# Second key buffers, smaller gate-weight loads, joined head-pair borders and one expert fewer rewritten, in an encoder block

## The diff under test

Keys get a second buffer, so those of a pair are loaded one pair ahead. Queries keep one buffer for pairs 0, 1, 2 and 4; pair 3 has its own, in half of the values of the second head group, whose half of a head pair is no longer needed then (these values are now laid out by head pair), and pair 5 has its own where gate weights stood. Gate weights from the fourth on are loaded by 256 columns, so that half of the weight memory is free for keys. The borders have 8, 8, 2 and 2 gate tiles, and the other steps take 108 tiles in their first 73. The last block of a head pair of neighbourhood attention and the first of the next form one of 8 rows. Nine experts are rewritten instead of ten: expert 2 is now read as float32. The pacing counter goes to 4.4 instead of 3.8 before neighbourhood attention and takes every second group, not every third, in it.

```diff
-PRE = [1, 2, 3, 4, 6, 7, 9, 10, 12, 14]
+PRE = [1, 3, 4, 6, 7, 9, 10, 12, 14]
...
+        wgt = ring_at("wgt", M_W, 2, [128, 8, CW], BF16)
...
+        N_WP = 8
+        def load_wgt(e, ci):
+            e.wait_ge(b_mm, chunk_end[13 if ci < 18 else ci - 2])
+            col0 = chunks[ci][1]
+            e.dma_start(out=wgt[ci % 2][:], in_=win_d[:, col0:col0 + CW].rearrange("(c p) n -> p c n", p=128)).then_inc(wgt_ld[ci % 2], 16)
...
-                    load_wpair(e, ci // 2 + 1)
+                    if ci // 2 + 1 < N_WP:
+                        load_wpair(e, ci // 2 + 1)
+                    else:
+                        load_wgt(e, 2 * N_WP)
+                        load_wgt(e, 2 * N_WP + 1)
...
-                    if due >= 3.8:
-                        due -= 3.8
+                    if due >= 4.4:
+                        due -= 4.4
...
-        qD = [at("qD0", M_S, [128, S], BF16), at("qD1", M_W, [128, S], BF16)]
-        kD = [at("kD0", M_S + 8 * K, [128, S], BF16), at("kD1", M_W + 8 * K, [128, S], BF16)]
+        qa, qb, qc = at("qa", M_S, [128, S], BF16), at("qb", M_V1, [128, S], BF16), at("qc", M_W, [128, S], BF16)
+        ka, kb = at("ka", M_S + 8 * K, [128, S], BF16), at("kb", M_W + 8 * K, [128, S], BF16)
+        qD = [qa, qa, qa, qb, qa, qc]
+        kD = [ka, kb, ka, kb, ka, kb]
...
+        GAP = {0: 8, 1: 8, 2: 2, 3: 2}
         for pi in range(5):
             gs = []
             for k in range(16):
-                n_c += 1
                 if k == 15 and pi < 4:
-                    m_ = 8
+                    m_ = GAP[pi]
                 else:
-                    m_ = 2 if n_c * 23 % 80 < 23 else 1
+                    n_c += 1
+                    m_ = 108 * n_c // 73 - 108 * (n_c - 1) // 73
...
+                    if n == GS + 16:
+                        e.wait_ge(b_mm, GS + 16)
+                        C_load_k(e, 1)
                     if n == NB - 1:
                         e.wait_ge(b_mm, NB)
-                        C_load_pair(e, 5)
+                        C_load_q(e, 5)
                         D_load_pair(e, 0)
...
-                if kind == 's' and i + 1 in end_c.values() and i + 1 < NF:
-                    C_load_pair(e, (i + 1) // 16)
+                if kind == 's' and i == 15:
+                    e.wait_ge(c_s, 16)
+                    C_load_q(e, 1)
+                    C_load_k(e, 2)
+                if kind == 's' and i == 31:
+                    e.wait_ge(c_s, 32)
+                    C_load_q(e, 2)
+                    C_load_k(e, 3)
+                if kind == 's' and i == 34:
+                    e.wait_ge(c_win, 16)
+                    C_load_q(e, 3)
+                if kind == 's' and i == 47:
+                    e.wait_ge(c_s, 48)
+                    C_load_q(e, 4)
+                    C_load_k(e, 4)
+                if kind == 's' and i == 63:
+                    e.wait_ge(c_s, 64)
+                    C_load_k(e, 5)
...
-                if due >= 3.8:
-                    due -= 3.8
+                if due >= 4.4 and not (c_at < 32 and c_at % 16 >= 14):
+                    due -= 4.4
...
-        NBLK = 4 * 9
+        NBLK = 4 * 8 + 1
-        def na_low(i):
-            return (0, 4, 0) if i == 0 else (0, 7, 1)
+        def na_low(hp, i):
+            return (0, 4, 4 if hp else 0) if i == 0 else (0, 7, 1)
...
-            for k in range(4, NGD, 3):
+            for k in range(4, NGD, 2):
                 e.wait_ge(d_s, k)
                 convert_next(e, 1)
...
-                    D_pv(e, n, na_high(i), hp * 9 + i + 1, fresh=True, first=(m == 0), last=(m == 3 and i == 7))
+                    D_pv(e, n, na_high(i), hp * 8 + i + 1, fresh=True, first=(m == 0), last=(n == NGD - 1))
```

More of the change, by code:

```diff
@@ L249, in build_program @@
         hT = at("hT", M_HT, [128, 8, S], BF16)
-        Vg = [at("Vg%d" % g, (M_V0, M_V1)[g], [128, 32, 256], BF16) for g in range(2)]
+        V1 = at("V1", M_V0, [128, 32, 256], BF16)
+        V4 = at("V4", M_V1, [128, 2, 32, 128], BF16)
         V16 = at("V16", M_V2, [128, 2, 32, 128], BF16)
@@ L289, in build_program @@
         w_ld = sems("w_ld", 2)
+        wgt_ld = sems("wgt_ld", 2)
         b_mm = sem("b_mm")
@@ L392, in v_place @@
                 return vst[(n - VN0) // 4 % NVST][:, a % 4, :]
-            return V16[:, :, a, :] if ci == 2 else Vg[ci][:, a, :]
+            return V1[:, a, :] if ci == 0 else (V4, V16)[ci - 1][:, :, a, :]
         def v_bank(n):
             b_ = psA[n % 4][:, 0:CW]
-            return b_.rearrange("p (h c) -> p h c", h=2) if itemsB[n][1] == 2 else b_
+            return b_.rearrange("p (h c) -> p h c", h=2) if itemsB[n][1] in (1, 2) else b_
         def v_free(e, n):
@@ L437, in psA_free @@
                 e.wait_ge(b_nrm, nq[n])
+        N_WP = 8
[3 more added lines that the diff above has]
+            e.dma_start(out=wgt[ci % 2][:], in_=win_d[:, col0:col0 + CW].rearrange("(c p) n -> p c n", p=128)).then_inc(wgt_ld[ci % 2], 16)
         def wchunk(ci):
+            if ci >= 2 * N_WP:
+                return wgt[ci % 2][:]
             return wbf[ci // 2 % 2][:, :, (ci % 2) * CW:(ci % 2) * CW + CW]
@@ L444, in build_program @@
         c_w = [0, 0]
-        for pr in range((len(chunks) + 1) // 2):
+        for pr in range(N_WP):
             own = [ci for ci in (2 * pr, 2 * pr + 1) if ci < len(chunks)]
@@ L498, in B_mm_pe @@
             n, ci, kd, j, tb = itemsB[i]
-            if n == first_of[ci]:
+            if n == first_of[ci] and ci < 2 * N_WP:
                 e.wait_ge(w_ld[ci // 2 % 2], w_landed[ci])
+            elif n == first_of[ci]:
+                e.wait_ge(wgt_ld[ci % 2], 16 * ((ci - 2 * N_WP) // 2 + 1))
             g_ = n - GS
@@ L744, in B_sp @@
                         e.wait_ge(stg_st[k], 16 * qd_st[k])
-                    C_load_pair(e, 0)
+                    C_load_q(e, 0)
+                    C_load_k(e, 0)
         def B_store(e, n, dst, r0, tb):
@@ L773, in build_program @@
         ones64 = cstb[:, B_ONES:B_ONES + 64]
-        qd_ld = sems("qd_ld", 2)
+        qd_ld = sems("qd_ld", 6)
         c_s = sem("c_s")
@@ L866, in build_program, with C_load_q, C_load_k @@
         order.append(('p', NC_ - 1))
-        def C_load_pair(e, pi):
+        def C_load_q(e, pi):
             g, hp = pairs[pi]
-            k_ = pi // 5
             row = (4 * g + 2 * hp) * 64
[L872 to L875, removed]
+            e.dma_start(out=qD[pi][:], in_=qkT_d[row:row + 128, :]).then_inc(qd_ld[pi], 16)
+        def C_load_k(e, pi):
+            g, hp = pairs[pi]
+            row = 768 + (4 * g + 2 * hp) * 64
+            e.dma_start(out=kD[pi][:], in_=qkT_d[row:row + 128, :]).then_inc(qd_ld[pi], 16)
         def BC_sp(e):
@@ L908, in C_score_pe @@
                 e.wait_ge(b_vdve, nv_dve[GS - 1])
-            if i in (NF, 0) or itemsC[i - 1][0] != pi:
-                e.wait_ge(qd_ld[k_], 32 if k_ else 32 * (pi + 1))
+            if i % 16 == 0:
+                e.wait_ge(qd_ld[pi], 32)
             if i == NF:
@@ L917, in C_score_pe @@
             sp_ = sps[1 if i < NF else i % 2]
-            q3 = qD[k_][:].rearrange("p (u r) -> p r u", r=d)
-            k3 = kD[k_][:].rearrange("p (u r) -> p r u", r=d)
+            q3 = qD[pi][:].rearrange("p (u r) -> p r u", r=d)
+            k3 = kD[pi][:].rearrange("p (u r) -> p r u", r=d)
             for a in range(2):
@@ L945, in C_pv_pe @@
                             lhsT = ones64
-                        elif g == 2:
-                            lhsT = V16[:, hp, r * nblk + 2 * jj + a, s_ * 64:s_ * 64 + 64]
+                        elif g:
+                            lhsT = (V4, V16)[g - 1][:, hp, r * nblk + 2 * jj + a, s_ * 64:s_ * 64 + 64]
                         else:
                             hc = (2 * hp + s_) * 64
-                            lhsT = Vg[g][:, r * nblk + 2 * jj + a, hc:hc + 64]
+                            lhsT = V1[:, r * nblk + 2 * jj + a, hc:hc + 64]
                         ins = e.matmul(bank[ps_, o:o + w], lhsT=lhsT, rhs=pt[n % 3][:, s_, f:f + w], start=first, stop=last)
@@ L1076, in BC_pool @@
         def BC_pool(e):
-            due = 0.0
+            due, c_at = 0.0, 0
             for (kind, i) in order:
+                if kind == 's':
+                    c_at = i
                 if kind == 'g':
                     n, ci, kd, j, tb = itemsB[i]
-                    if n == first_of[ci] and ci % 2 == 0 and ci // 2 + 1 < (len(chunks) + 1) // 2:
-                        load_wpair(e, ci // 2 + 1)
+                    if n == first_of[ci] and 2 * N_WP < ci + 0 and ci + 1 < len(chunks):
+                        load_wgt(e, ci + 1)
                 if kind == 'p' or kind == 's' and i >= NF:
@@ L1182, in D_pool @@
                 D_load_bias(e, h)
-            for k in range(4, NGD, 3):
+            for k in range(4, NGD, 2):
                 e.wait_ge(d_s, k)
                 convert_next(e, 1)
-                if 64 <= k < 67:
+                if 64 <= k < 66:
                     for c in range(8):
```

(18 more changed lines are left out.)

## The program it belongs to

```python
h = rms_norm(x, norm1_g)
proj = h @ w_in                                   # 5888 columns
qa, ka, va, qn, kn, vn, ga, gn = jnp.split(proj, SPLIT_POINTS, axis=-1)
# dilated attention: 3 groups of 4 heads, (window, dilation) = (128,1), (512,4), (2048,16);
# rms norm of q and k, rotary; groups merged with weights softmax(lse); then @ w_dil_branch
# neighbourhood attention: 8 heads on a 64x64 grid, 8x16 keys a query, 2-D bias; @ w_na_branch
merged = sigmoid(ga) * y_a + sigmoid(gn) * y_b
x = x + merged @ w_out
h2 = rms_norm(x, norm2_g)
aff = softmax(h2 @ w_router)                      # 16 experts
gates, idx = top_k(aff.T, 512)                    # each expert picks 512 tokens
y = (silu(xin @ w_gate) * (xin @ w_up)) @ w_down  # xin = h2[idx], for each expert
x = x.at[idx].add(y * gates)
```

## Baseline

| | |
|---|---|
| median of 3 runs | 2253.96 us (2249.22 to 2254.05) |
| the profiled execution | 2261.28 us |
| its span on the slowest core (core 5) | 2259.4 us (cores 2222.1 to 2259.4) |
| TensorE busy | 2004.4 us, 89% of the span |
| mean granted TensorE clock of that core | 0.949 |
| gates with dilated attention, about | 564 to 946 us |
| sixth dilated pair alone, about | 946 to 989 us |
| neighbourhood attention, about | 989 to 1190 us |

### One profiled run, no edit

The page is one execution under the profiler, slowest core; times in us unless marked ns, Lnnn a source line. Parts: engine busy times, 40 slices in busy tenths (PEclk is TensorE's granted clock), DMA queues, the critical chain, the costliest instruction groups (busy, mean ns, idle before and its releaser), DMA issues.

```text
span 2259.4 us, 43527 instructions; the slowest of 8 cores (2222.1 to 2259.4 us)
## 1 busy us (share of the span) xinstructions
PE 2004.4 (89%) x14675; PEld 1086.6 (48%) x14675; DVE 1036.4 (46%) x1748; ACT 1042.7 (46%) x1708; POOL 586.6 (26%) x706
## 2 busy tenths in 40 slices
PE   5999998997989799678879999539999999999997
PEld 5954443456434334344546666334444444444443
DVE  4568984441434444454457777554223222322210
ACT  5567776761434754356654566512223222322232
POOL 4246662111111011111114333203122222222221
PEclk9999999998999999769999999859999999999999
DMA  9659998998689788997846775674869989899994
GB/s 248 171 85 146 145 143 134 139 165 163 104 167 150 129 143 154 179 218 137 142 102 202 231 225 196 181 162 124 231 186 163 265 162 238 208 187 207 238 166 69
DMA packets 141093, 384.32 MB, mean 170 GB/s; under 512 B 14928, under 2 KB 58192, under 8 KB 124752
## 3 DMA queue, kind: packets, MB, share of 16 engines
q0 software_dynamic: 58720, 170.56, 50.9%
q1 hardware_dynamic: 69776, 198.40, 30.6%
q10 hardware_dynamic: 12384, 12.58, 1.8%
HBM read 401.03 MB, written 163.58 MB: 250 GB/s over the span
## 4 chain that ended last, share of the span: by engine, by line
PE 70%; DMA 12%; DVE 6%; ACT 6%; issue 5%; POOL 1%; DVEq 0%; ACTq 0%; SPq 0%; POOLq 0%
PE ps_psA L515 13%; PE ps_psG L1867 10%; PE ps_psG L1873 10%; PE ps_psG L1889 10%; PE ps_psA L511 5%; PE ps_psX L1462 5%; DMA qkT<-sb_stg 4%; DMA sb_kD<-qkT 3%; PE ps_psE L1479 2%; PE ps_sps L926 2%; DMA vn<-sb_vst 2%; PE ps_spn L1238 2%; DMA sb_wbf<-w_in 1%; PE ps_tpF L1450 1%; PE ps_psE L1477 1%
## 5 line engine op out<-in xcount | busy, mean ns | idle before, releaser
L515 PE MATMUL ps_psA<-sb_hT,sb_wbf 128*128 128x512 bf16 x2304 | 554.0, 385 | 21.8 <-DVE sb_stg L676 10.2
L515 PEld LDWEIGHTS ps_psA<-sb_hT,sb_wbf 128*128 128x128 bf16 x2304 | 218.0, 99 | 305.2 <-issue 74.3
L1966 DVE TENSOR_TENSOR sb_actT<-sb_sa,ps_psG 128x512 bf16<-128x512 f32 x128 | 88.0, 688 | 475.5 <-PE ps_psG L1873 475.5
L1867 PE MATMUL ps_psG<-sb_xinT,sb_wgu 128*128 128x512 bf16 x1024 | 243.5, 381 | 1.0 <-DVE sb_xinT L1938 1.0
L1873 PE MATMUL ps_psG<-sb_xinT,sb_wgu 128*128 128x512 bf16 x1024 | 242.3, 379 | 0.0
L1889 PE MATMUL ps_psG<-sb_wdn,sb_actT 128*128 128x512 bf16 x1024 | 223.6, 379 | 1.2 <-DVE sb_actT L1966 1.2
L1913 ACT ACTIVATE sb_sa<-ps_psG 128x512 f32<-128x512 f32 x128 | 76.5, 598 | 319.3 <-PE ps_psG L1867 319.3
L1801 POOL DMA_INDIRECT out<-sb_yst,sb_idx_all x64 | 101.0, 1579 | 296.0 <-ACT sb_yst L1929 266.0
L511 PE MATMUL ps_psA<-sb_wbf,sb_hT 128*128 128x256 bf16 x1280 | 149.5, 277 | 22.0 <-ACT sb_vst L489 15.1
L1873 PEld LDWEIGHTS ps_psG<-sb_xinT,sb_wgu 128*128 128x128 bf16 x1024 | 100.4, 98 | 121.4 <-issue 1.1
L1867 PEld LDWEIGHTS ps_psG<-sb_xinT,sb_wgu 128*128 128x128 bf16 x1024 | 99.4, 98 | 119.5 <-issue 3.0
(11 more groups left out here) (168 smaller groups left out, 3149.2 us busy)
## 6 DMA issues: line engine op xcount, KB each, us to landing
sb_wgu<-wcv SPq DMA_DIRECT2D x40, 1024.0 KB, 16.0
sb_xt<-x SPq DMA_DIRECT2D x64, 512.0 KB, 6.2
wcv<-w_gate POOLq DMA_DIRECT2D x80, 256.0 KB, 12.0
qkT<-sb_stg SPq DMA_DIRECT2D x80, 256.0 KB, 18.9
wcv<-w_up POOLq DMA_DIRECT2D x80, 256.0 KB, 9.1
wcv<-w_down POOLq DMA_DIRECT2D x80, 256.0 KB, 7.8
sb_wdn<-wcv SPq DMA_DIRECT2D x20, 1024.0 KB, 17.0
sgT<-sb_stg SPq DMA_DIRECT2D x64, 256.0 KB, 7.2
```

Of the source, the lines that this page charges most:

```text
L515: ins = e.matmul(ps[:], lhsT=wb_[:, c, j * 128:(j + 1) * 128], rhs=hT[:, c, tb * 512:(tb + 1) * 512], start=(c == 0), stop=(c == 7))
L1867: ins = e.matmul(pa[:], lhsT=wgu[2 * k_][:, c, fsl], rhs=xT[:, c, :], start=(c == 0), stop=(c == 7))
```

## On the chip

The edit saved 1.5% of the run time.

The changed kernel took 2221.97 us (median of 4 runs, 2215.79 to 2410.43) against 2254.01 us before (4 runs): a ratio of 0.9845, 95% interval 0.9804 to 0.9886.

What follows compares the result with a forecast made beforehand. The matmul engine was taken to set the pace between the borders and sit idle at them. Gains and losses of 26 + 5 + 8 - 5 = 34 us gave about 2220 us; predicted 2221 us, range 2203 to 2241 us.

Steps and rivals of the forecast that it cites:

- Waits for the keys: Head-pair borders in the gates: keys loaded a pair ahead cut 32.3 us of matmul waits to 5 to 7, gaining about 26.
- Late window sums: Matmul waits for the vector engine's window sums, 21.2 us before: 5 us of gain counted, from fewer rewrites in flight.
- Nothing ahead of the first gate tile: Stretch before the gates: the prediction's sum has no term for it, neither gain nor loss.
- Neighbourhood attention: Waits for a closed block, 17.3 us: three joins take out about 8 us; more rewrites there cost 2 us.
- the 2 us: Neighbourhood attention: loss expected because more rewrites fall into that stage, 2 us.
- Tail of the fifth pair: Last steps of the fifth head pair: no gate tiles left to fill them, 3 us lost.
- expert 2 read as float32: Experts: reading expert 2 as float32 should hide behind expert 1 as the others do; no loss in the sum.
- the way to a slower kernel: First experts: expert 2's float32 pieces arrive late, matmul engine idles some 40 us, giving 2260 us; slower had chance 0.04.

## Review

### Why the prediction was right, and which of its steps were not

The time came out at 2221.97 us where 2221 us was forecast. But the sum met it by two misses that cancel, so the terms matter more than their total.

The main cause of the measured gain is the second key buffer, working together with thinner rewriting. Matmul waits for keys at the borders of head pairs were 32.3 us; they are gone, and 5.1 us for queries are left. The gates and the stretch behind them went from 416.9 to 387.7 us, by 29 us. With the old order of loads put back in the changed kernel, 22.4 us of waits for keys returned and these stretches took 402.6 us, so some 15 of the 29 us hang on the second buffers. With the rewriting alone changed they took 404.9 us, 12 us less than before. Timed as a whole, with buffers and joins alone, on the old rewriting, the kernel stood at 0.9897 of its time before (0.9862 to 0.9932), with the rewriting alone at 0.9977 (0.9941 to 1.0013), with both at 0.9845 (0.9804 to 0.9886). So most of the gain of the whole comes from buffers and joins, since what the rewriting gives early it takes back in neighbourhood attention. Of that, the joined blocks are a part, which the stretches place at 3 to 6 us and the timed runs higher.

Waits for the keys, 26 us of gain. Right for the change as a whole, with its size: about 5 us were to be left at the fifth border, and 5.1 were. The step took the early borders to be safe behind 8 gate tiles because the keys had moved ahead. That alone is not enough: with the old rewriting kept, a store of a gate tile behind the border's loads took 26.8 us, queries took 21.6 us to land, and the gates took 349.7 us instead of 333.7. Nor are the 26 us the buffers' alone, to which the sum gave them: with single buffers put back the kernel lost 15 us in these stretches, and fewer rewrites shortened the waits for keys even with one buffer (22.4 us for 32.3). The changed kernel also thins the rewrites and pauses them near these borders. How much each of the two gives was not separated.

Late window sums, waits of the matmul engine for the vector engine's sums over a window, 5 us of gain from fewer rewrites in flight. Mis-sized: in the gates they went from 8.3 to 7.9 us (mean of the cores). With the rewriting alone they fell to 5.0 us, and with buffers and joins alone to 5.4 us. Why they did not in the changed kernel was not found.

Nothing ahead of the first gate tile. This stretch was left out of the sum, and it gave 24 us in the first profiled execution (424.7 to 400.9) and 18.5 us when the kernel was profiled again. The thinner rewriting alone gave 13.6 us there, and with buffers and joins alone, on the old rewriting, the stretch took 425.9 us, as before. The engines that fill the staging buffers of queries, keys and values wait for stores, the stores share the transfer engines with the rewrites, and the waits on the value buffers fell from 14.5 to 1.8 us, with the rewriting alone to 7.1 us. The trace of the kernel before shows it: a matmul wait of 15.1 us on a value buffer, nearly as long as that for the keys at the worst border (16.5 us), in a stretch with the transfer engines full. The rest of the gain, 5 to 10 us, varies from run to run by as much and was not explained.

Neighbourhood attention, 8 us of gain for the joins and 2 us of loss for more rewrites. The sign of the sum was wrong: the stage went from 186.9 to 200.2 us. The joins took out the waits for a closed block (17.1 to 0.7 us, mean), but most of it came back as waits on issue, so that 3 to 6 us of the 8 were left. The failing term is the 2 us. With a rewrite every third group put back, the stage took 183.4 us, some 15 us less. With the rewriting alone it took 202.0 us, 15.1 us more than before.

The cost does not come through the data of the stage: the matmul engine stops between matmuls that wait for nothing. These waits on issue were 2.5 us before and are 25.4 us in the changed kernel. With rewrites every third group they were 14.4 us, with the half blocks closed by themselves again (36 blocks for 33) also 14.4 us, with the rewriting alone changed 14.2 us, and with buffers and joins alone 13.8 us. So denser rewriting and joined blocks add some 11 to 12 us each, and their sum is what the changed kernel has.

What the engine waits for is its own instructions. Counted in instructions, the 76 stops of the eight cores fall on 16 places, 238 to 244 matmuls and weight loads apart, six of them on all cores, and each stop ends 1.0 to 1.6 us after a 16 KB packet of an instruction queue has landed (0.7 to 1.7 us for all 494 such stops of the eight kernels profiled). Why these packets come late is less certain: that the rewrites hold them up in the transfer engines fits the runs, as the share of the transfer engines was 0.74 before and 0.85 to 0.88 in all the others, but when a packet was asked for stands in no record.

A part of the cost is clock: the granted clock of the stage was 0.917 before and 0.890 after, and for the same matmuls the engine's busy time rose from 156.5 to 161.4 us; with rewrites every third group it was 156.4 us.

The Trainium skill ("Runtime: NRT & Kernel Launch", section "Instruction fetch mechanics") says that each engine fetches its instructions in 16 KiB blocks over its own DMA queue, and that crossing a block is mostly hidden. The 16 KB packets and the even spacing of the stops agree. That the cost is mostly hidden agrees with the kernel before (2.5 us in the stage) and not with the changed kernel, where it was 25.4 us, in gaps of up to 4.7 us on core 4 and 7.3 us on core 6.

Tail of the fifth pair, whose last steps have no gate tiles to fill them, 3 us of loss, and expert 2. The first can't be seen by itself, since the stretch behind the gates fell by 8.5 us in all. For the second, expert 2 read as float32 was to hide behind expert 1. That was right: the experts took 727.7 us against 726.6, so one more such expert stays hidden, and the way to a slower kernel that was named, 40 us of idle time among the first experts, did not come.

So the two misses are about 24 us of gain that was not counted ahead of the gates, and about 19 us between the 6 us of gain expected in neighbourhood attention and the 13 us of loss found. They nearly cancel.

### What to carry to other kernels

Background transfers have a price in every stage that they run in, and moving them is a change of its own: list each stage with its slow stores and loads, and ask what fewer or more of them there does. A second buffer removes a wait only if the queue that fills it has room at that time. Look also for idle time of the matmul engine on issue in a stage of many short matmuls: shortening its other waits can then give little, because the engine only arrives sooner at the next gap. Compare the cores then: idle time that falls on the same instruction on all of them, at even distances in instructions, points, as here, to the fetch of instructions and not to a wait for data.

### What the runs showed of the hardware

With the transfer engines 0.88 busy (mean of the cores; on core 4 the software-driven queue alone 0.69), the matmul engine stood still for 25.4 us in a stage of about 200 us between instructions without waits, in gaps of up to 4.7 us on core 4. With the transfer engines 0.74 busy, and 36 blocks in place of 33, it was 2.5 us. The gaps came at the same instructions on all cores, 238 to 244 matmuls and weight loads apart, and ended 1.0 to 1.6 us after a 16 KB instruction packet had landed. Nineteen such packets were moved in the stage on core 4, each 0.9 to 1.7 us long once begun. In the longest gap, 4.7 us, the engine had stood for 2.2 us when the packet began, the packet took 1.05 us, and the matmuls went on 1.5 us after its end.
